# A two-block hybrid network on one core: TensorE work and DVE work reordered at five places

### What does this kernel compute?

```python
x = x + y @ w_out
x = x + memory_cross_attention(rmsnorm(x, norm_xattn), rmsnorm(mem, norm_mem), w_q, w_kv, w_o)  # 4 heads of 256
h = rmsnorm(x, norm_mlp)
x = rmsnorm(x + square(relu(h @ mlp_w_up)) @ mlp_w_down, norm_final)
# second block
z = rmsnorm(x, norm_gain_2) @ w_in_2      # q, k, v, gate_a, u, v_in, gate_b, g_merge
q, k = axial_rope(rmsnorm(q)), axial_rope(rmsnorm(k))
y_a = (block_attention(q, k, v) * silu(gate_a)) @ w_proj_attn
y_b = (gelu(u) * spatial_mix(layernorm(gelu(v_in))) * silu(gate_b)) @ w_proj_gmlp
y = g[0] * y_a + g[1] * y_b
return rmsnorm(x + y @ w_out_2, final_gain)
```

### Which lines change?

Five places are touched. On DVE, `head_lo` (the low parts of the rotated query and key heads) is spread over other slabs, and with it on ScalarE `head_stack`, which issues the transfers that stack them. Four of the eight products `x_res * norm_final * rstd` move from behind the tile of `S_V2` to the place after `rs_all`. On TensorE, the first cross-attention scores move into the slab after them; nine matmuls of the third slab of the cross-attention output go ahead of the last quarter of the first two, into another PSUM bank; in the last projection the first twelve matmuls of the second slab go ahead of the last three of the first.

```diff
 # ScalarE
-                for f in {S_GA: (0, 1), S_GA + 1: (2,), S_GA + 2: (3,), S_GA + 3: (4,)}.get(s, ()):
+                for f in {S_GA + 1: (0,), S_GA + 2: (1,), S_GA + 3: (2,), S_GB: (3, 4)}.get(s, ()):
                     head_stack(f)
 # DVE, residual
-                    tt(x_res[:, n, :], psum[(s0 + n) % 2][:], x_res[:, n, :], ALU.add).then_inc(D("tile_taken"), 1)
+                    bank = (s0 + n) % 2 + (2 if (k, n) == (1, 2) else 0)
+                    tt(x_res[:, n, :], psum[bank][:], x_res[:, n, :], ALU.add).then_inc(D("tile_taken"), 1)
...
             tt(rs_all[:], rs_all[:], rstd[:], ALU.mult).then_inc(D("rs_all_ready"), 1)
+            for n in range(KC // 2):
+                step(stt(x_res[:, n, :], x_res[:, n, :], V("norm_final", n), rstd[:], ALU.mult, ALU.mult))
             dve.wait_ge(S("column_done"), 2 + 1)
...
-                    for n in range(KC):
+                    for n in range(KC // 2, KC):
                         step(stt(x_res[:, n, :], x_res[:, n, :], V("norm_final", n), rstd[:], ALU.mult, ALU.mult))
...
-                for f in {S_U + 3: (0, 1), S_GA: (2,), S_GA + 1: (3,), S_GA + 2: (4,)}.get(s, ()):
+                for f in {S_U + 3: (0,), S_GA: (1,), S_GA + 2: (2,), S_GA + 3: (3, 4)}.get(s, ()):
                     head_lo(f)
 # TensorE
                 if s == S_XQ:
                     slab_and_sums(s, 0)
+                elif s == S_XQ + 2:
+                    begin(s)
+                    part(s, b_hi, b_lo, range(2))
+                    pe.wait_ge(S("tile_taken"), S_XQ + 2)
+                    xscores(0)
+                    part(s, b_hi, b_lo, range(2, KC)).then_inc(S("slab_done"), 1)
                 else:
                     slab(s, b_hi, b_lo)
-                if (s - S_XQ) % 2 == 1:
+                if (s - S_XQ) % 2 == 1 and s > S_XQ + 1:
...
             xout(XH - 1)
+            pe.wait_ge(S("w_lo_ready"), S_XO + 3)
+            part(S_XO + 2, a_hi, a_lo, range(3), at=2)
             for n in range(2):
                 part(S_XO + n, a_hi, a_lo, late, "a_lo_ready", 2 * KC).then_inc(S("slab_done"), 1)
-            for n in range(2, KC):
+            part(S_XO + 2, a_hi, a_lo, range(3, KC), at=2).then_inc(S("slab_done"), 1)
+            for n in range(3, KC):
                 slab(S_XO + n, a_hi, a_lo)
...
-            for n in range(KC):
-                slab(S_OUT2 + n, y_hi, y_lo, "ym_lo" if n == 0 else None)
+            begin(S_OUT2)
+            part(S_OUT2, y_hi, y_lo, range(KC - 1), "ym_lo")
+            begin(S_OUT2 + 1)
+            part(S_OUT2 + 1, y_hi, y_lo, range(KC // 2))
+            part(S_OUT2, y_hi, y_lo, range(KC - 1, KC), "ym_lo").then_inc(S("slab_done"), 1)
+            part(S_OUT2 + 1, y_hi, y_lo, range(KC // 2, KC)).then_inc(S("slab_done"), 1)
+            for n in range(2, KC):
+                slab(S_OUT2 + n, y_hi, y_lo)
```

### What did one profiled run look like?

The page is one execution under the profiler, slowest core; times in us unless marked ns, Lnnn a source line. Parts: engine busy times, 40 slices in busy tenths (PEclk is TensorE's granted clock), DMA queues, the critical chain, the costliest instruction groups (busy, mean ns, idle before and its releaser), DMA issues.

```text
span 1265.7 us, 20864 instructions
## 1 busy us (share of the span) xinstructions
PE 1227.5 (97%) x8361; PEld 992.4 (78%) x8361; DVE 680.3 (54%) x821; ACT 552.1 (44%) x749; POOL 529.4 (42%) x245
## 2 busy tenths in 40 slices
PE   9999999877999999999999999999999999999997
PEld 6887777777878777888888888888777777877876
DVE  8877558776595432463152251344488765442832
ACT  6344563443534334532232232235243478885242
POOL 4333337303567422754444444446443322333453
PEclk9999999999999999999999999999999999999998
DMA  7552222100362211322222223222422421121221
GB/s 274 187 158 84 67 67 77 43 4 5 121 217 97 83 50 34 117 85 98 100 100 100 89 95 100 100 100 95 146 83 83 125 67 53 65 67 67 100 100 67
DMA packets 35099, 119.40 MB, mean 94 GB/s; under 512 B 4544, under 2 KB 4800, under 8 KB 34624
## 3 DMA queue, kind: packets, MB, share of 16 engines
q1 hardware_dynamic: 30624, 106.19, 24.8%
q10 hardware_dynamic: 4384, 11.93, 3.0%
HBM read 110.50 MB, written 2.10 MB: 89 GB/s over the span
## 4 chain that ended last, share of the span: by engine, by line
PE 76%; DVE 16%; ACT 3%; issue 3%; DMA 0%; DVEq 0%; POOL 0%; POOLq 0%; SPq 0%; ACTq 0%
PE banks L1452 20%; PE banks L1454 20%; PE banks L1453 20%; DVE y_mid L869 2%; DVE qk L869 1%; PE banks L1947 1%; PE banks L1963 1%; PE banks L2052 1%; PE banks L2037 1%; DVE qk_lo L869 1%; DVE x_res L877 1%; DVE yk L869 1%; DVE vv L869 1%; PE banks L1475 1%; PE banks L1521 1%
## 5 line engine op out<-in xcount | busy, mean ns | idle before, releaser
L386 POOL TENSOR_TENSOR w_lo<-w_raw,w_hi 128x1024 fp32r<-128x1024 f32 x144 | 352.2, 2446 | 512.9 <-ACT w_hi L443 512.8
L443 ACT ACTIVATE w_hi<-w_raw 128x1024 fp32r<-128x1024 f32 x144 | 152.8, 1061 | 305.9 <-PE banks L1454 202.0
L1454 PE MATMUL banks<-a_hi,w_lo 128*128 128x512 f32 x608 | 237.0, 390 | 0.0
L1452 PE MATMUL banks<-a_hi,w_hi 128*128 128x512 f32 x576 | 229.1, 398 | 4.7 <-DVE a_lo L869 2.6
L1453 PE MATMUL banks<-a_lo,w_hi 128*128 128x512 f32 x576 | 224.4, 390 | 0.0
L1454 PE MATMUL banks<-b_hi,w_lo 128*128 128x512 f32 x384 | 149.4, 389 | 0.0
L869 DVE TENSOR_TENSOR x_res<-banks,x_res 128x512 f32<-128x512 f32 x62 | 42.9, 692 | 179.7 <-PE banks L1454 177.0
L1452 PEld LDWEIGHTS banks<-a_hi,w_hi 128*128 128x128 f32 x576 | 108.2, 188 | 35.3 <-issue 8.1
L1454 PEld LDWEIGHTS banks<-a_hi,w_lo 128*128 128x128 f32 x608 | 114.1, 188 | 24.4
L386 POOL TENSOR_TENSOR w_lo<-w_raw,w_hi_mlp 128x1024 fp32r<-128x1024 f32 x36 | 87.3, 2426 | 108.9 <-ACT w_hi_mlp L443 108.9
L1453 PEld LDWEIGHTS banks<-a_lo,w_hi 128*128 128x128 f32 x576 | 108.3, 188 | 21.3 <-issue 0.2
(11 more groups left out here) (392 smaller groups left out, 2325.9 us busy)
## 6 DMA issues: line engine op xcount, KB each, us to landing
w_raw<-in_weights SPq DMA_DIRECT2D x188, 512.0 KB, 3.2
x_in<-in_x SPq DMA_DIRECT2D x4, 512.0 KB, 7.2
decay<-in_decay ACTq DMA_DIRECT2D x1, 2048.0 KB, 8.8
rot<-raw SPq DMA_DIRECT2D x32, 64.0 KB, 2.6
x_res<-in_x ACTq DMA_DIRECT2D x4, 512.0 KB, 4.5
consts<-in_consts SPq DMA_DIRECT2D x1, 1093.0 KB, 11.6
q_twice<-q_twice ACTq DMA_DIRECT2D x8, 128.0 KB, 3.0
k_stack<-qk_lo ACTq DMA_DIRECT2D x8, 128.0 KB, 2.5
```

What stands on the lines that cost most here:

```text
L386: nc.gpsimd.tensor_tensor(o, a, b, op).then_inc(S(name), 1)
L443: return nc.scalar.activation(o, a, f, **kw)
L1452: mm(o, high[:, w], hi[:, kc, :], start=kc == first, stop=False)
L1454: done = mm(o, w_lo[:, s % 4, w], hi[:, kc, :], start=False, stop=kc == last)
```

### How fast was the old version?

| | |
|---|---|
| median of three | 1268.5 us (1268.02 to 1273.49) |
| the profiled execution: time, span | 1267.46 us, 1265.7 us |
| TensorE busy, matmuls | 1227.5 us (97%), 8361 |
| DVE, ScalarE, GpSimd busy | 680.3, 552.1, 529.4 us |
| granted TensorE clock, mean | 0.996 |
| one slab matmul, 128x512 | 389 ns |
| two consecutive matmul starts in a slab, 1203.05 to 1203.28 us | 0.23 us (24 in 5.4 us) |

### What was predicted before the run?

The prediction took TensorE to bound the kernel, busy 1227.5 of 1265.7 us. Five closed waits gave 5.3 us gross, less 1.1 us for a new wait, net 4.2 us: 1264.3 us expected, 8 times in 10 between 1261.3 and 1268.2.

### Did it help?

New time over old: 0.9968, so close to no change.

The changed kernel takes 1265.17 us (median of 13 runs, 1262.45 to 1267.9) against 1268.83 us (13 runs), a ratio of 0.9968 with a 95% interval of 0.9958 to 0.9979: 4.1 us less by the ratio (0.0032 x 1268.83), 2.7 to 5.3 by its interval; the two medians are 3.7 us apart. The profiled execution has a span of 1263.4 us against 1265.7 and the same mean clock, 0.996. In the series with the experiments the kernel before was timed again; one of its 13 executions took 1537.15 us at a mean granted clock of 0.751 and is left out of the ratios.

What follows compares the result with a forecast made beforehand.

Steps and rivals of the forecast that it cites:

- the fifth place: Last projection: the wait for y_lo, 0.9 us idle, about 1.0 us with overlap; a new wait leaves that stage no gain.
- TensorE bounds every touched stretch: Touched stretches: TensorE runs slabs back to back, a start every 0.226 us; moving other engines' work gains only its waits.
- The four gains: Waits closed outside the last projection: each worth its idle time plus 0.16 us of lost pipeline overlap.
- first scores: First cross-attention scores: they wait 0.8 us for the last query tile, about 0.95 us with overlap.
- key tile: A query slab waits 0.8 us for the key tile, behind eight residual products on DVE; 0.9 us with overlap.
- cross-attention output: Waits 0.72 us for a_lo, 0.9 us with overlap; nine matmuls (2.0 us) placed ahead cover it.
- gate tile: Gate slabs wait 1.4 us for a gate tile behind the head low parts, about 1.55 us with overlap.
- The new wait in the last projection: Third slab's weight split takes 4.0 us, TensorE arrives after 2.9 us, so it waits about 1.1 us.
- The moved DVE products: Moved products on DVE: they fit where DVE waits for TensorE anyway; no matmul is added.
- The strongest way to the other side: First attention scores: some 1 us stacking slack; if DVE falls behind, they come 5 to 8 us late, kernel about 1270 us.

Runs made afterwards that it cites:

- all six kernels: Kernel before (1268.83 us), changed kernel (1265.17), changed with six matmuls ahead (1262.83) or old last projection (1263.17), before with only head low parts (1266.79) or residual products (1268.92).

### Why the prediction held, and where its terms were off

**Main cause.** TensorE had five single waits in the touched places. The change closes all five, worth 5.96 us, and opens one new wait, worth 1.24 us, in the last projection: net 4.72 us by the traces, 4.1 us (2.7 to 5.3) by the times. With only six of the twelve matmuls placed ahead in that projection, the new wait does not arise and its 192 matmuls take 43.29 us in place of 44.53; with that place put back in its old order they take 44.49. So the fifth place contributes nothing, and the four others all of it. The two places on DVE were also run alone and gave back 1.65 and 1.08 us in their own stretches; the two in the cross-attention were not, and what they are worth, 1.08 and 1.00 us, is read from their stretches in the kernels with and without them.

**TensorE bounds every touched stretch, and only its waits count.** This held. In the first query slabs the stretch went from 28.07 us with 27.29 busy to 26.99 with 26.99 busy, in the gate slabs from 40.00 with 38.62 busy to 38.36 with 38.36 busy. The same matmuls, no gap left. The other two shorter stretches keep one short wait each: 0.34 us for `prob_t` in the cross-attention output, the same as before, and 0.63 us for `sq` (0.44 before) in the one up to the first rotation product.

**The four gains, forecast as 0.95, 0.9, 0.9 and 1.55 us.** They were 1.08, 1.09, 1.00 and 1.64 us (first scores, key tile, cross-attention output, gate tile): right in mechanism, each 0.1 to 0.2 us too small. The sum took the idle time of the row and 0.16 us of lost overlap, but not that the first matmul behind the wait starts slowly. In the kernel before, behind the wait for y_lo in the last projection, the first matmul lasts 0.50 us in place of 0.39 and its successor starts 0.34 us after it in place of 0.226. From 1212.12 over 1213.36 to 1213.70 us that is 1.58 us for two steps that take 0.45 otherwise: 1.13 us lost where the row says 0.85 idle. The Trainium skill (Perfetto Trace Analysis, Tensor Engine Instruction (MATMUL, LD_WEIGHTS)) says that the profiler estimates a matmul's end instead of observing it; by that an idle time between modelled ends is not the loss, and the trace agrees: the loss read from starts, 1.13 us, is what closing the wait gave back, 44.44 - 43.29 = 1.15 us with six matmuls placed ahead.

**The new wait in the last projection, forecast as 1.1 us against a gain of 1.0.** The step was right: the third slab's weights use the first slab's buffer, so rounding on ScalarE (1.06 us) and the subtraction on GpSimd (2.38 us) begin only when the first slab is done. From the start of that slab's last matmul (1212.68 us) to the end of the subtraction (1216.68) are 4.0 us, as forecast, and twelve matmuls, 2.7 us, do not cover them. The row shows 0.95 us idle before the third slab; in the length of the stretch the wait costs 1.24 us. The stage changed by +0.09 us where +0.1 was forecast.

**The moved DVE products fit where DVE waits anyway.** This held: the four of the eight residual products that were moved ahead ran from 908.55 to 913.68 us, and DVE's next input was ready only at 914.3 us. The two DVE moves do not touch each other: with the products alone moved the wait for the key tile went and that for the gate tile stayed at 1.4 us; with the head low parts alone spread the gate wait went and the key-tile wait stayed at 0.8 us.

**The strongest way to the other side: the last head parts are stacked too late for the first attention scores, 1270 us.** It did not happen. The last of the stacking transfers were issued at 1007.2 us, the slowest stacking transfer of this kernel landed 4.9 us after issue, so by 1012.1 us, and the first attention scores started at 1012.91 us with no idle time before them. The margin by that bound is 0.8 us, close to the 1 us that was estimated. The later place was not free for the transfers: the ten of them landed 4.5 us after issue in the median, against 2.4 us in the kernel before (3.9 us with the head parts alone spread); why is not shown, and it ate into this margin. DVE's slow products are there in both kernels: a product of two SBUF operands that takes 0.69 us elsewhere took 2.71 from 1001.45 us, beside a GpSimd subtraction of two SBUF operands that ran from 1001.05 to 1003.61. The Trainium skill (SBUF — State Buffer, Who interferes with whom) says that a DVE instruction with two SBUF inputs contends with a GpSimd instruction that reads SBUF, and one with at most one SBUF input, outside the 2-port perf modes, does not. The trace agrees: the slowed product ended 0.55 us after the subtraction, while a product of one PSUM and one SBUF operand took its usual 0.69 us from 1006.79 us, inside a subtraction that ran from 1006.49 to 1008.95.

**The time.** The forecast was 1264.3 us (1261.3 to 1268.2), with the most weight on a change within 0.5%; measured were 1265.17 us, 0.32% less than before. What missed is the size of the waits, five of them 5.3 us forecast and 5.96 in the traces, net 4.2 and 4.7; the times, with an interval of 2.6 us, cannot tell the two apart. The profiled executions alone would have shown only 2.3 us less, because the untouched first part of the program came out 2.3 us later in the one after.

### What carries over to other kernels?

Before matmuls of slab s + 1 are pulled ahead into a wait of slab s, count what is left behind slab s: whatever starts only when slab s is done, here the split of slab s + 2 at 4.0 us, must fit in the matmuls that remain. Pull ahead only what covers the wait, 6 here and not 12. Price a wait of TensorE by the distances between matmul starts: take the time from the last start ahead of it to the second start behind it, and subtract two usual distances; and compare stretches between the same two instructions, not spans, when the gain is smaller than the spread of the rest of the program.

### What did the runs show of the hardware that was not expected?

- A slab matmul behind a wait of about 1 us is slower, at a granted clock of 1.00: 0.47 to 0.50 us in place of 0.39 by its row, and 0.31 to 0.34 us to the next start in place of 0.226. So a wait costs some 0.3 us more than its idle row (1.13 for 0.85, and 1.64 for the gate slabs' 1.37). It is not the idle time as such: the first slab matmul behind the small spatial products shows the same 0.50 and 0.34 us (1006.22 and 1006.56 us in the changed kernel) with no idle time of TensorE before it. Behind the wait the matmul's weight load (PEld in the rows below, from the kernel before) starts together with it, where in the stream it starts 0.23 us ahead; that this is the cause was not tested.

```profile
1213.36 0.19 PEld L1452 LDWEIGHTS banks<-y_hi,w_hi 128*128 128x128 f32 x1 [1.28 <-DVE y_lo L869]
1213.36 0.50 PE L1452 MATMUL banks<-y_hi,w_hi 128*128 128x512 f32 x1 [0.85 <-DVE y_lo L869]
```

- The first part of the program, from its first slab matmul to the first memory slab, is the same in all six kernels and took 282.5 to 285.3 us in their profiled executions. This spread of 2.8 us is larger than any single one of the five gains, and it does not go with the change: 282.5 to 285.1 us in the three kernels with the changed cross-attention, 283.9 to 285.3 in the three without. Behind it the executions agree far more closely where nothing is changed: from the first MLP slab to the transposes of the value tile all six take 386.38 or 386.39 us.
